# Other pairs of q and k column groups in two units of the second layer's input projection

### Which function is being tuned?

```python
# layer 1: x = x + spatial_gating_layer(x, ...)   layer 2, with D = B_WIDTH = 2048:
def forgetting_attention_layer(x, norm_g, w_in, f_bias, q_norm_g, k_norm_g, w_out):
    h = rms_norm(x, norm_g)
    proj = h @ w_in                       # (512, 2048) @ (2048, 4*2048 + 16)
    q, k, v, z, f_logit = jnp.split(
        proj, [B_WIDTH, 2 * B_WIDTH, 3 * B_WIDTH, 4 * B_WIDTH], axis=-1)
    q = rms_norm(q.reshape(b, s, B_HEADS, B_HEAD_DIM), q_norm_g)
    k = rms_norm(k.reshape(b, s, B_HEADS, B_HEAD_DIM), k_norm_g)
    ...
    # causal softmax of q.k * scale + forget sums, times v
    y = out * jax.nn.silu(z)
    return y @ w_out
```

### What does the change do?

Two pairs of the list are changed. An entry (g0, g1) of a qk unit is the group of q and the group of k. The first unit pairs q's group 1 (was 2) with k's group 2, the fifth pairs q's group 2 (was 1) with k's group 0. Groups count from 0.

```diff
     KIND = ["qk", "vz", "qk", "vz", "qk", "vz", "vz", "qk"]
 
-    HALVES = [(2, 2), (0, 1), (0, 1), (1, 0), (1, 0), (2, 3), (3, 2), (3, 3)]
+    HALVES = [(1, 2), (0, 1), (0, 1), (1, 0), (2, 0), (2, 3), (3, 2), (3, 3)]
```

### Where does the old version spend its time?

How to read it: one execution, slowest core, us unless ns; L and a number is a source line. 1 busy time by engine, 2 the same in 40 slices (tenths; PEclk the granted TensorE clock), 3 DMA queues, 4 the chain that set the end, 5 groups by cost and what they waited for, 6 DMA issues and landing times.

```text
span 2357.4 us, 26512 instructions
## 1 busy us (share of the span) xinstructions
PE 2277.1 (97%) x10413; PEld 1857.8 (79%) x10413; DVE 1617.6 (69%) x1676; ACT 1065.7 (45%) x1319; POOL 144.8 (6%) x197
## 2 busy tenths in 40 slices
PE   6999999999999999999999989999999999999999
PEld 5787788788788878878888867777777777778887
DVE  8778777877877777763222467875877777566665
ACT  5755545454544444552222534443454444344432
POOL 0011011000000000000000000110110100111000
PEclk9999999999999999999999999999999999999999
DMA  7678777776776777765444566695686687834333
GB/s 243 225 252 269 242 249 237 227 241 211 243 231 216 234 219 240 237 223 167 99 115 114 128 139 171 197 278 160 200 276 206 193 280 229 306 124 161 107 94 116
DMA packets 233084, 477.49 MB, mean 203 GB/s; under 512 B 19872, under 2 KB 26576, under 8 KB 231936
## 3 DMA queue, kind: packets, MB, share of 16 engines
q1 hardware_dynamic: 191056, 366.53, 51.6%
q0 software_dynamic: 18768, 67.28, 8.1%
q10 hardware_dynamic: 23136, 41.98, 4.8%
HBM read 393.90 MB, written 81.82 MB: 202 GB/s over the span
## 4 chain that ended last, share of the span: by engine, by line
PE 74%; DVE 11%; issue 6%; DMA 6%; ACT 2%; POOL 1%; SPq 0%; DVEq 0%; ACTq 0%; POOLq 0%
PE ps L1210 16%; PE ps L1212 15%; PE ps L1211 15%; PE ps L1368 5%; PE ps L1367 5%; PE ps L1369 5%; DVE u_lo L1657 4%; DMA t_rows<-t 3%; PE ps L1590 3%; PE ps L1592 2%; PE ps L1591 2%; ACT u_hi L725 2%; DVE raw L1642 2%; PE ps L1457 1%; PE ps L1513 1%
## 5 line engine op out<-in xcount | busy, mean ns | idle before, releaser
L725 ACT ACTIVATE u_hi<-raw 128x1536 fp32r<-128x1536 f32 (+1 forms) x320 | 544.7, 1702 | 800.4 <-PE ps L1212 767.7
L1657 DVE TENSOR_TENSOR u_lo<-raw,u_hi 128x1536 fp32r<-128x1536 f32 (+1 forms) x320 | 647.1, 2022 | 253.1 <-ACT u_hi L725 252.3
L1210 PE MATMUL ps<-u_hi,x1h 128*128 128x512 f32 x1280 | 511.1, 399 | 51.3 <-DVE u_lo L1657 45.5
L1211 PE MATMUL ps<-u_lo,x1h 128*128 128x512 f32 x1280 | 501.9, 392 | 0.0
L1212 PE MATMUL ps<-u_hi,x1l 128*128 128x512 f32 x1280 | 501.5, 392 | 0.0
L1210 PE MATMUL ps<-u_hi,x2h 128*128 128x512 f32 x960 | 380.2, 396 | 2.9 <-DVE u_lo L1657 2.3
L1212 PE MATMUL ps<-u_hi,x2l 128*128 128x512 f32 x960 | 374.6, 390 | 0.0
L1211 PE MATMUL ps<-u_lo,x2h 128*128 128x512 f32 x960 | 374.5, 390 | 0.0
L1210 PEld LDWEIGHTS ps<-u_hi,x1h 128*128 128x128 f32 x1280 | 242.1, 189 | 130.2 <-DVE u_lo L1657 67.5
L1212 PEld LDWEIGHTS ps<-u_hi,x1l 128*128 128x128 f32 x1280 | 242.1, 189 | 52.0
L1211 PEld LDWEIGHTS ps<-u_lo,x1h 128*128 128x128 f32 x1280 | 242.3, 189 | 47.9
(11 more groups left out here) (232 smaller groups left out, 2426.4 us busy)
## 6 DMA issues: line engine op xcount, KB each, us to landing
raw<-in_a_w_in_dram SPq DMA_DIRECT2D x280, 512.0 KB, 4.4
raw<-in_b_w_in_dram SPq DMA_DIRECT2D x184, 512.0 KB, 4.8
t_rows<-t ACTq DMA_DIRECT2D x160, 256.0 KB, 4.8
raw<-t_rows SPq DMA_DIRECT2D x160, 256.0 KB, 4.7
w_raw<-in_a_w_out_dram SPq DMA_DIRECT2D x128, 256.0 KB, 2.9
w_raw<-in_b_w_out_dram SPq DMA_DIRECT2D x64, 256.0 KB, 2.8
vz<-vz_rows POOLq DMA_DIRECT2D x16, 512.0 KB, 5.5
t<-yT_rows SPq DMA_DIRECT2D x28, 256.0 KB, 3.6
```

The costliest lines, as they stand in the source:

```text
L725: act.activation(u_hi[:, u_of(g), 0:n, :], raw_of(g)[:, 0:n, :], ACT.Copy).then_inc(hi1_ready, 1)
L1210: pe.matmul(dst[:, t, :], a, u_hi[:, s, pos, :], start=first, stop=False, skip_group_check=more)
L1211: pe.matmul(dst[:, t, :], a, u_lo[:, s, pos, :], start=False, stop=False, skip_group_check=more)
L1657: dve.tensor_tensor(u_lo[:, u_of(g), 0:n, :], raw_of(g)[:, 0:n, :], u_hi[:, u_of(g), 0:n, :].bitcast(F32), ALU.subtract).then_inc(lo1_read ...
```

### How fast was the old version?

| | before |
|---|---|
| time, median of 3 runs (lowest, highest) | 2358.54 us (2357.53, 2359.57) |
| profiled execution: its time, its span | 2359.33 us, 2357.4 us |
| mean granted TensorE clock | 0.996 |
| TensorE busy (share of the span) | 2277.1 us (97%) |
| VectorE busy | 1617.6 us (69%) |
| ScalarE busy | 1065.7 us (45%) |
| DMA, mean rate over the span | 203 GB/s |
| chain that ended last | PE 74%, DVE 11%, issue 6%, DMA 6%, ACT 2%, POOL 1% |

### Did it help?

Change in run time: -0.19%.

| | before | after |
|---|---|---|
| time, median of 20 runs each (lowest, highest) | 2359.52 us (2353.75, 2363.25) | 2355.59 us (2350.76, 2359.74) |
| ratio, 95% interval | | 0.9981 (0.9973 to 0.9989) |
| profiled execution: its time, its span | 2359.33 us, 2357.4 us | 2359.74 us, 2358.0 us |
| mean granted TensorE clock | 0.996 | 0.994 |

The kernel became faster by 0.19%, about 4.5 us (0.0019 of 2359.5), with an interval of 2.6 to 6.4 us. Single runs of either kernel spread over 9 us, and the profiled execution after happens to be the slowest of its twenty. So the two spans say nothing; the stretches do.

A forecast was written before the change was run, and what follows sets the result against it. The prediction took TensorE to set the pace where the change acts. It summed 0 for the work and at most 1 us either way for the landings to 2358.5 us, with a range of 2356 to 2361 us.

The forecast's parts named there:

- That work, bytes, waits and order stay.: First and fifth unit: shapes, bytes, 2 KB pieces, number of loads, waits and order stay, nothing removed or added; 0 for the work.
- That TensorE sets the pace and only short waits can be won.: First and fifth unit: TensorE idles only for low parts, 8.1 us in five waits and 3.1 us in three.
- That distance shows no price, since the landings were 4.8, 4.6 and 4.6 us.: Weight loads: pieces 8192, 10240 and 6144 bytes apart land in these times, so changing the distance costs nothing.
- At most 1 us either way for the landings.: First and fifth unit: late loads cost VectorE 3.3 us in either window, only part reaching TensorE; hence at most 1 us.
- The other side: Fifth unit: 4096-byte distance serves pieces serially, landings rise about 1 us, half of 16 steps pass it on; about 2366 us, slower 0.04.

### Why was the prediction wrong?

The forecast was no change, 2358.5 us within 2356 to 2361. Measured were 2355.59 us, just below the range, and a ratio of 0.9981 (0.9973 to 0.9989), so a gain that is small but clear of the noise. It lies just within the 0.2% that the prediction gave a chance of 0.93; but no mechanism for a gain was named, and that the price was so small owes something to only one of eight units holding the slow pair.

**The main cause.** The first unit of the second layer loaded q's group 2 beside k's group 2, two 2 KB pieces of a weight row that lie 8192 bytes apart and begin at an even group. The DMA engines serve this pair slowly: 71 us of engine time for a MB in the window of 1380 to 1460 us, against 55 us after the change, at the same bytes and number of packets. The unit's 256 KB loads landed in 7.0 us before and 4.7 us after, and VectorE's longest wait for a weight load fell from 3.3 to 0.8 us. With only the first unit's loads put back to the old pair, the changed kernel measured a ratio of 0.9998 (0.9989 to 1.0007) to the kernel before: no gain was left to measure. With equal groups in all eight units, which makes four such slow pairs, it took 2382.03 us, 22 us more than before. It is the pair and not the distance: with group 1 beside group 1 in seven units and group 3 beside group 3 in the last, also 8192 bytes apart, the kernel took 2354.00 us (0.9986, 0.9978 to 0.9995), at 55 us for a MB.

**That work, bytes, waits and order stay.** Right. Both profiles count 26512 instructions, with the same number on each engine, and the queue of the weight loads moves the same bytes in the first unit's window (11.54 and 11.53 MB).

**That TensorE sets the pace and only short waits can be won.** Right for the most part. The first unit's TensorE waits for low parts (the low halves of the weight sums, which VectorE makes from loaded weights) fell from 8.1 to 5.6 us; in this pair of traces TensorE's busy time in the unit fell as well, from 86.3 to 84.4 us, with the clock.

**That distance shows no price, since the landings were 4.8, 4.6 and 4.6 us.** This step failed: from these landings it took the first unit's loads to be as quick as the others. Distance alone indeed has no price, but these two pieces have one. The window of the first unit held only 16 loads of 512 KB; its 256 KB loads, in the same answer, took 7.0 us, longer for half the bytes, and were left out. And a median landing hides how busy the engines are. The windows of the trace before had it, the last two numbers being the DMA share and GB/s:

```profile
1380.00:1460.00 80.00, 71.95 (x305) 57.56 (x304) 59.22 (x57) 39.30 (x40) 1.48 (x1) 0.96 0.73 178
1480.00:1540.00 60.00, 58.35 (x265) 47.80 (x264) 46.32 (x43) 26.58 (x22) 8.54 (x5) 1.00 0.66 206
```

A larger share for a lower rate was the sign of a slow access.

**At most 1 us either way for the landings.** This is the term that was mis-sized. The first unit, measured from its first low part to that of the second, took 94.3, 92.2 and 91.9 us in the traces where it alone had the slow pair, 92.8 in the mean, and 90.0, 90.0 and 89.4 us in three with a fast pair, 89.8 in the mean: 3 us. Most of it is idle time of TensorE: its waits for low parts in the unit were 8.1, 6.7 and 7.2 us in the same slow traces and 5.6, 4.5 and 5.0 us in the fast ones, 2.3 us less in the mean. The rest, 0.7 us, is busy time (86.3, 85.5 and 84.7 us, then 84.4, 85.6 and 84.4), which goes with the granted clock, a term that the sum left out. Between the kernels before and after it made 1.9 us of the 4.3. That the slow pair lowers the clock is not shown: the mean granted clock of the unit was 0.96 in the first two slow traces but also in the fast one in which the first unit's loads alone were changed, and 0.98 in the other three. At 0.96 the unit took 94.3 and 92.2 us with the slow pair and 90.0 with the fast one; at 0.98, 91.9 us with the slow pair, and 90.0 and 89.4 with a fast one. So at an equal clock some 2 to 4 us remain for the loads.

**The other side was sought in the wrong unit.** The prediction feared that 4096 bytes would slow the fifth unit. With only its loads changed the kernel measured 1.0003 (0.9994 to 1.0011), and its 512 KB loads landed in 4.9 us against 4.6. The 2.4 us by which the fifth unit was shorter in the trace after (80.0 against 82.4) are those of one execution of the kernel before at a lower clock: with its loads unchanged and only the first unit's loads changed it took 80.5 and 79.5 us.

**The range.** Three runs before lay within 2 us, and the range was built on them. In 20 runs the same kernel spread from 2353.75 to 2363.25 us, with a median of 2359.52. The median after lies 0.4 us below the range.

**What stays open.** The size: with the first unit's loads alone changed the ratio was 0.9993 (0.9984 to 1.0003), about 1.7 us, and with group 1 beside group 1 there 0.9992 (0.9982 to 1.0001); the whole change measured 4.5 us. The intervals overlap between 0.9984 and 0.9989, so about 3 us would suit both, as the 3 us from the lengths of the unit would, and no run shows another part that gains. But by their times alone the kernel with only the first unit's loads changed and the one with only these put back (0.9998) can't be told apart; it is the traces that part them. From the first to the last low part of the second layer the three traces with the slow pair in the first unit alone took 692.5, 689.9 and 689.1 us, the three with a fast pair there 686.9, 687.4 and 685.1, which is 4.0 us in the mean (with 2.4 us of the lower clock in one of them). Why groups 0 and 2 are slow beside their equals and groups 1 and 3 are not was not found. The Trainium skill, "DMA: Bandwidth & Descriptors", section "Latency and other measured facts", reports copies that slow down when the row pitch in memory is a large power of two, and calls the mechanism an inference. No run here varies the row pitch. Here the pitch of a row is 8208 x 4 = 32832 bytes, no power of two, and the runs show a dependence on the start of the pieces besides their distance, so whether the two effects are related stays open.

### What carries over to other kernels?

Two loads with equal shapes, bytes and packets can differ by 30 to 50% in DMA engine time for a MB through their addresses alone (71 and 80 us against 55, in windows that hold a few other loads too), so a change of columns is not free of consequence where the loads run just ahead of their use. Work out the engine time for a MB (share x 16 x window / MB) of each stage and compare stages: one that needs more for the same kind of load has a slow access pattern, even if its median landing looks normal. And where an effect of 2 us is sought in runs that spread over 9 us, magnify it: equal groups in all units, four slow pairs in place of one, turned it into 22 us.

### What did the runs show of the hardware?

- Pieces of 2 KB, 8192 bytes apart, in rows of 32832 bytes: starting at q's column group 2 they took 71 us of engine time for a MB (in a window that also holds other loads), at group 2 of v 86 us, at group 0 78 to 80 us, at groups 1 and 3 55 to 57 us. Two pieces 10240 bytes apart (first unit after the change) took 55 us, 6144 apart (fifth unit before, window of 1740 to 1800 us) 53, 4096 apart (the same window after) 55.
- Another transfer on the queue of the slow loads was late with them: the reads of t_rows landed in 5.3 to 5.4 us in the four traces with a slow first unit and in 4.1 to 4.4 us in the four with a fast one.
- In the trace before, the granted clock fell to 0.57 in the window of 1388 to 1392 us, after TensorE had been busy for 1.71 of the 4 us ahead, and again in that of 1412 to 1416 us, after 1.88 of 4. With the fifth unit's loads alone changed, a window with 1.91 of 4 us busy (1408 to 1412 us) was followed by a clock of 1.00. The 4 us ahead of it had 4.00 us of busy time there and 2.54 in the trace before, so the two stalls were not alike.
